# The order of two passes in a mixture of experts: the double pass first, the round of 64 slots last, for experts of 97 to 160 tokens

### What is the reference?

```python
def moe_ffn(h, w_router, b_router, w_gu, b_gu, w_down, b_down):
    logits = (hf @ w_router + b_router).astype(jnp.float32)
    top_vals, top_idx = lax.top_k(logits, TOP_K)        # TOP_K = 4
    gates = jax.nn.softmax(top_vals, axis=-1)
    ...
    def expert_block(args):
        xb, e = args
        gu = xb @ w_gu[e] + b_gu[e]                     # 1024 -> 2 x 1024
        gate = jnp.minimum(gu[:, :D_EXPERT], SWIGLU_LIMIT)
        up = jnp.clip(gu[:, D_EXPERT:], -SWIGLU_LIMIT, SWIGLU_LIMIT)
        glu = gate * jax.nn.sigmoid(SWIGLU_ALPHA * gate)
        return ((up + 1.0) * glu) @ w_down[e] + b_down[e]   # 1024 -> 1024
    ...
    ys = ys.astype(jnp.float32) * row_w[:, None]
    out = jax.ops.segment_sum(ys, row_tok, num_segments=T)
```

### Which lines change?

For an expert of 97 to 160 tokens, the double pass now runs first, with slots 0 to 63 and slots 128 to 159, and the round of slots 64 to 127 runs last. Giving the chunks back and gathering for the next expert follow the last pass, so that they move from the double pass to the round of 64. `rest` names the round whose first 32 slots the double pass takes; `final` says whether a pass is its expert's last. The other three classes of experts run the same passes as before.

```diff
 def passes(rounds):
-    marks = {1: ((0, 4),), 2: ((0, 2),), 3: ((0, 2), (2, 1)), 4: ((0, 1), (1, 1), (2, 1), (3, 1))}[rounds]
-    return [(r, at, u, rounds in (2, 3) and r == rounds - 2) for r, (at, u) in enumerate(marks)]
+    return {1: ((0, None, 0, 4),), 2: ((0, 1, 0, 2),), 3: ((0, 2, 0, 1), (1, None, 2, 2)),
+            4: ((0, None, 0, 1), (1, None, 1, 1), (2, None, 2, 1), (3, None, 3, 1))}[rounds]
+
+
+def ends(few, at, u):
+
+    return at + (u if few is None else 2 * u) == ROUNDS
...
-            def double(e, r, at, u):
+            def double(e, r, rest, at, u, final):
...
                 def few(ks):
                     for k in ks:
                         last = gu_few(k, u)
-                        gu_freed(last, k)
+                        if final:
+                            gu_freed(last, k)
                     return last
...
-                gather(r + 1).then_inc(x_full.sem, u)
+                gather(rest).then_inc(x_full.sem, u)
...
-                pe.wait_ge(pick_ready.sem, pick_ready.at(2, e))
-                gather(0, 0).then_inc(x_full.sem, u)
+                if final:
+                    pe.wait_ge(pick_ready.sem, pick_ready.at(2, e))
+                gather(0 if final else r + 1, 0).then_inc(x_full.sem, u)
...
-                    last.then_inc(*((dn_used.sem, 1) if j < 3 else (y_full.sem, u)))
+                    if j == 3:
+                        last.then_inc(y_full.sem, u)
+                    elif final:
+                        last.then_inc(dn_used.sem, 1)
...
-                for r, at, u, pair in passes(rounds):
-                    if pair:
-                        double(e, r, at, u)
+                for r, rest, at, u in passes(rounds):
+                    if rest is not None:
+                        double(e, r, rest, at, u, ends(rest, at, u))
                     else:
-                        single(e, r, at, u, at + u == R)
+                        single(e, r, at, u, ends(rest, at, u))
...
-            def double(e, at, u):
+            def double(e, at, u, final):
                 to = at + u
-                dve.wait_ge(x_full.sem, x_full.at(R + to, e))
-                select(e + 1).then_inc(pick_ready.sem, 1)
+                if final:
+                    dve.wait_ge(x_full.sem, x_full.at(R + to, e))
+                    select(e + 1).then_inc(pick_ready.sem, 1)
                 wide_hidden(at, u, e)
```

More of the change, by code:

```diff
@@ L1231, in double @@
                 turn_gates(r, 0)
-                turn_gates(r + 1, T).then_inc(sg_full.sem, 2 * u)
+                turn_gates(rest, T).then_inc(sg_full.sem, 2 * u)
                 pe.wait_ge(g_ready.sem, g_ready.at(2 * to, e))
-                pe.wait_ge(pick_ready.sem, pick_ready.at(2, e))
-                gather(0, 0).then_inc(x_full.sem, u)
+                if final:
+                    pe.wait_ge(pick_ready.sem, pick_ready.at(2, e))
+                gather(0 if final else r + 1, 0).then_inc(x_full.sem, u)
                 pe.wait_ge(sg_ready.sem, sg_ready.at(R + at + 2 * u, e))
@@ L1790, in expert @@
             def expert(e, rounds):
-                for r, at, u, pair in passes(rounds):
-                    if pair:
+                for _, rest, at, u in passes(rounds):
+                    if rest is not None:
                         double(e, at, u)
@@ L2308, in expert @@
             def expert(e, rounds):
-                for r, at, u, pair in passes(rounds):
-                    if pair:
-                        double(e, at, u)
+                for _, rest, at, u in passes(rounds):
+                    if rest is not None:
+                        double(e, at, u, ends(rest, at, u))
                     else:
-                        single(e, at, u, at + u == R)
+                        single(e, at, u, ends(rest, at, u))
                 dve.wait_ge(sg_full.sem, sg_full.at(R, e))
```

### What did one profiled run look like?

How to read it: one execution, slowest core, us unless ns; L and a number is a source line. 1 busy time by engine, 2 the same in 40 slices (tenths; PEclk the granted TensorE clock), 3 DMA queues, 4 the chain that set the end, 5 groups by cost and what they waited for, 6 DMA issues and landing times.

```text
span 2095.9 us, 31088 instructions
## 1 busy us (share of the span) xinstructions
PE 2003.0 (96%) x12274; PEld 1303.3 (62%) x12275; DVE 906.1 (43%) x1591; ACT 642.1 (31%) x972; POOL 56.3 (3%) x65
## 2 busy tenths in 40 slices
PE   6998999989999999999999999999999999999999
PEld 4864333323333333333333598889999999799999
DVE  2523122112211221122122367876885549776874
ACT  1422111111111111111111335544664344634653
POOL 0000000000000000000000220000000020000000
PEclk9997999999999999999999999999999999999999
DMA  9785999469999999999999564324564644235553
GB/s 338 280 326 228 423 426 425 183 253 425 426 426 427 428 425 425 426 428 426 425 384 427 205 181 141 121 81 144 179 199 144 184 131 141 81 121 161 183 190 111
DMA packets 186466, 580.51 MB, mean 277 GB/s; under 512 B 21472, under 2 KB 138976, under 8 KB 150400
## 3 DMA queue, kind: packets, MB, share of 16 engines
q1 hardware_dynamic: 186368, 579.08, 71.4%
HBM read 577.74 MB, written 1.31 MB: 276 GB/s over the span
## 4 chain that ended last, share of the span: by engine, by line
PE 72%; DMA 20%; DVE 4%; ACT 2%; issue 1%; SPq 0%; ACTq 0%; DVEq 0%
DMA ring<-in_w_gu 17%; PE bank L1096 15%; PE bank L1104 7%; PE bank L1361 3%; PE bank L817 3%; PE bank L1594 3%; PE bank L1362 3%; PE bank L1363 3%; PE bank L1596 3%; PE bank L1595 3%; PE bank L887 2%; PE bank L1042 2%; PE bank L1056 2%; DMA ring<-in_w_in 2%; PE bank L1610 2%; PE bank L1612 1%
## 5 line engine op out<-in xcount | busy, mean ns | idle before, releaser
L1096 PE MATMUL bank<-ring,heap 128*64 128x512 f32 x2112 | 474.2, 601 | 24.1 <-DMA ring<-in_w_gu 24.1
L1096 PEld LDWEIGHTS bank<-ring,heap 128*64 128x64 f32 x2112 | 146.4, 138 | 330.1 <-issue 281.7
L2249 DVE TENSOR_SCALAR heap<-bank 128x256 f32<-128x256 f32 x66 | 25.0, 420 | 685.3 <-PE bank L1096 685.3
L1104 PE MATMUL bank<-ring,heap 128*64 128x512 f32 x1120 | 249.5, 596 | 0.3 <-DVE heap L2306 0.3
L1747 ACT ACT_TABLE_LOAD x32 | 41.1, 1283 | 500.7 <-DVE heap L2249 500.7
L1594 PE MATMUL bank<-h_hi,w_hi 128*128 128x256 f32 x640 | 182.4, 285 | 4.6 <-DVE w_lo L2576 4.6
L2576 DVE TENSOR_TENSOR w_lo<-ring,w_hi 128x2048 fp32r<-128x2048 f32 (+1 forms) x64 | 142.4, 2226 | 102.5 <-ACT w_hi L1953 102.5
L1361 PE MATMUL bank<-h_hi,w_hi 128*128 128x256 f32 x640 | 185.0, 289 | 1.2 <-DVE w_lo L2381 1.2
L1362 PE MATMUL bank<-h_lo,w_hi 128*128 128x256 f32 x640 | 182.1, 284 | 0.0
L1363 PE MATMUL bank<-h_hi,w_lo 128*128 128x256 f32 x640 | 181.9, 284 | 0.0
L1595 PE MATMUL bank<-h_lo,w_hi 128*128 128x256 f32 x640 | 181.8, 284 | 0.0
(11 more groups left out here) (361 smaller groups left out, 2989.1 us busy)
## 6 DMA issues: line engine op xcount, KB each, us to landing
ring<-in_w_gu SPq DMA_DIRECT2D x128, 2048.0 KB, 20.1
ring<-in_w_down SPq DMA_DIRECT2D x128, 1024.0 KB, 19.0
ring<-in_ffn_w_up SPq DMA_DIRECT2D x44, 1024.0 KB, 7.7
ring<-in_w_in SPq DMA_DIRECT2D x32, 1024.0 KB, 7.9
ring<-in_w_ada SPq DMA_DIRECT2D x24, 1024.0 KB, 10.4
ring<-in_ffn_w_down SPq DMA_DIRECT2D x16, 1024.0 KB, 5.7
ring<-in_w_out SPq DMA_DIRECT2D x8, 1024.0 KB, 5.0
ring<-in_w_in SPq DMA_DIRECT2D x3, 2048.0 KB, 26.9
```

The lines of the kernel that those rows point to most:

```text
L1096: last = mm(psum[g][both[f], :], gu_input(xgT, k), wt[:, g, f, :], start=False, stop=k == DT - 1, skip_group_check=True)
L1104: last = mm(psum[bank][FEW * f:FEW * f + n, :], x[:, o:o + n], wt[:, 512 * f:512 * (f + 1)], start=k == 0, stop=k == DT - 1)
```

### How long did it take before?

| What | Value |
|---|---|
| Time of the profiled execution | 2097.68 us |
| Its span | 2095.9 us |
| Granted TensorE clock, mean | 0.986 |
| PE busy | 2003.0 us (96%) |
| DVE busy | 906.1 us (43%) |
| ACT busy | 642.1 us (31%) |
| Chain that ended last | PE 72%, DMA 20%, DVE 4%, ACT 2%, issue 1% |
| GB/s in slices 7 to 12 of 40 | 425, 183, 253, 425, 426, 426 |
| Weight loads | `in_w_gu` x128 of 2048 KB, `in_w_down` x128 of 1024 KB |

### What did the forecast say?

The prediction took TensorE to set the pace in the one expert with two passes, with unchanged passes and idle times. Its terms summed to 0 us, 2097.7 us again; it forecast 2097.0 us, range 2088.5 to 2101.

### Faster or slower?

Change in run time: +0.17%.

The kernel got slightly slower: 2099.23 us against 2095.05 us (medians of 20 runs each), a ratio of 1.0017 with a 95% interval of 1.0009 to 1.0025. On 2095 us that is 3.6 us, between 1.9 and 5.2; the means of the runs also lie 3.6 us apart, the medians 4.2. The forecast was no change.

What follows compares the result with a forecast made beforehand.

Steps and rivals of the forecast that it cites:

- That the work stays the same: In the expert with two passes, both passes keep their matmuls when swapped, so their sum stays at 79.2 us.
- That the two idle times stay: The 3.78 us and 7.73 us of issue at this expert's ends stay, as both go with entering and leaving rare code.
- That the last chunk lands near 441 us, about as before: Next expert's load: first chunk given back near 411.5 us, then 12.58 MB at 426 GB/s take 29.5 us.
- its strongest way to the slower side: At this expert's exit, code loading queues behind weights; the 7.73 us gap doubles, giving 2105.4 us; chance of slower 0.05.
- The sum itself: Whole kernel: the change adds 0 us, so the time is 2097.7 us again.

### Why the prediction of no change was close, and what it missed

**The main cause.** One expert of the 32 has 97 to 160 tokens, and its class has code of its own. When TensorE leaves this code it stands idle until the next expert's first matmul, which waits for no weights: 7.73 us before the change and 9.82 us after. The change moved the next expert's weight load from 399.27 to 414.07 us, so that weights now stream until 446 us instead of 440 us, through that idle time. In the old order, with the weights made to stream until 446 us as well, the idle time became 13.10 us and the kernel 8.0 us slower (4.8 to 10.9). With the down loads cut to an eighth, so that next to nothing streams there, it was 7.85 us in the old order and 7.60 us in the new one, and no slowdown was left to see (2061.78 against 2060.09 us, with intervals of 8 and 9 us). So late weights beside the exit of the rare code cost the time, and the order of the passes by itself, with little to stream, costs nothing. Of the 2.77 us by which the load after this expert's exit came late, 2.09 us are this idle time; the kernel became 3.6 us slower (1.9 to 5.2).

**That the work stays the same: right.** The prediction held the sum of the two passes at 79.2 us in either order; 79.0 us was measured. It also said rightly that TensorE and not the loading sets the pace inside this expert, so that there was nothing there to win by giving chunks back sooner or later.

**That the two idle times stay: wrong, and this is the step that failed.** The prediction took 3.78 us at the entry and 7.73 us at the exit as fixed prices of rare code. The entry stayed near its value (4.00 us), since weights stream there in both kernels; with the loads cut it was 2.47 and 1.84 us. The exit grew by 2.09 us, to 9.82 us. The prediction also put the clock at the restart at nothing, which cost another 0.55 us (below).

**That the last chunk lands near 441 us, about as before: wrong by some 5 us.** The double pass now runs right behind an idle time, at a granted clock of 0.50 until 363 us, and takes 51.65 us instead of 49.0 us (its first eight gate and up records took 3.68 us; at 388.41 us before, at a granted clock of 1.00, they took 1.94 us). It ends at 409.55 us, not at 406.6 us; the first chunk is asked for at 414.07 us, not 411.5 us. At 426 GB/s the 12.58 MB take 29.5 us, which ends at 443.6 us by that request alone, and the traffic ended near 446 us. That this error made the other is not shown: by the prediction's own 441 us, weights would have streamed 4 us into the idle time at a full rate, and the two code packets came at 441.3 and 442.1 us. The prediction named this very danger, code loading behind streaming weights, as its strongest way to the slower side, but doubled the idle time for it (2105.4 us) and gave it a small chance. The mechanism came true at 2.1 us and not 7.7 us.

**The number: partly luck.** The forecast of 2097.0 us lies only 2.2 us from the measured 2099.23 us, because three runs put the kernel before at 2097.7 us; twenty runs give 2095.05 us. The base was 2.65 us too high, which hid most of the growth that the sum lacked. The sum itself gave 2097.7 us; it gives no reason for the 0.7 us taken off it.

**From 2.1 us to the whole time.** The idle time adds 2.09 us. The expert ends 0.12 us later (436.91 against 436.79 us). The next expert needs 7.15 us instead of 6.60 us from its start to the next request for weights (446.74 to 453.89 us, and 444.52 to 451.12 us before). From 448 to 450 us the granted clock was still 0.50, which is the 1.2 GHz level, where before it averaged 0.77. Together 2.09 + 0.12 + 0.55 = 2.76 us, and the next load is asked for 2.77 us later. From there the delay is handed on: the first weight transfer that TensorE then waits for starts 2.77 us later (600.64 against 597.87 us), and the last expert's output is added 2.92 us later (1184.89 against 1181.97 us). In the old order with late weights the next load came 6.54 us later and that last step 6.37 us later (1188.34 us). Both fit the measured 3.6 us (1.9 to 5.2) and 8.0 us (4.8 to 10.9). Behind the experts the traced executions differ either way: 1.3 of the 2.9 us came back after the change, and with the late weights in the old order 4.3 us more were lost, in the slowest of its nine runs. Nothing above explains these; single executions of one kernel scatter by more (2089.7 to 2098.98 us before).

**Is it code loading?** Packets of the queue that the profile names "instruction" stand inside each of these idle times. The table gives the start of a pair of them, read from narrow windows of the DMA view.

| Kernel | Idle from, us | Pair of packets starts, us into it | From there to the next matmul, us | Idle time, us |
|---|---|---|---|---|
| before | 436.79 | 2.5 | 5.2 | 7.73 |
| after | 436.91 | 4.4 | 5.4 | 9.82 |
| old order, late weights | 437.33 | 7.7 | 5.4 | 13.10 |
| old order, down loads cut | 431.10 | 2.2 | 5.7 | 7.85 |
| new order, down loads cut | 430.28 | 1.9 | 5.7 | 7.60 |

What grew is the time until the code packets start; from them to the next matmul it is 5.2 to 5.7 us in all five. And no such idle time stands between one expert of 64 slots and the next in the same loop (before, the next starts at 473.89 us without any). That makes it code loading as far as rows can show. The Trainium skill has such a mechanism in "Runtime: NRT & Kernel Launch", section "Instruction fetch mechanics": "A taken branch whose target isn't in the current 2-page window forces a DMA fetch of the target page before execution can continue". The trace agrees in that packets of code come before TensorE goes on, with 7.6 to 13.1 us at this exit; that the missed window is the reason, no run here shows. Which engine each packet belongs to can't be read from the profile.

**What stays open.** Each idle time is that of one execution. Weights until 446 us cost 2.1 us behind the round of 64 and 5.4 us behind the double pass. In the second of these a further packet of code falls into the idle time: it starts 1.5 us into it, where in the other four kernels a packet starts 1.1 to 1.3 us ahead of it. Why it came late there was not tried, and neither was what else differs between the two exits.

### What carries over to other kernels?

Where engines branch on data, the way out of a rare branch can be a stretch in which code is loaded, and here its length depended on what else the DMA engines did just then. A buffer given back later can cost time though no engine ever waits for its data: look at what will be streaming when the branch ends. And before working on when buffers come free, ask which stretch waits for them; here none did, so that the change had nothing to win.

### What did the runs show of the hardware that was not expected?

The price of leaving the branch had a floor, and it grew with the weights that streamed beside it. With the DMA engines nearly at rest it was 7.60 and 7.85 us, and a tail of weights over its first 3 us added nothing (7.73 us). With weights through nearly all of it, it was 9.82 us, and with weights through its first 9 us it was 13.10 us. At the entry it was 1.84 and 2.47 us with the down loads cut and 3.78 to 4.00 us with weights streaming. There too it went with a packet of code: this started 0.5 and 0.9 us before the idle time with the loads cut and 0.9 to 1.1 us into it with weights streaming, and TensorE went on 2.7 to 3.0 us after its start in all five kernels.

A few idle microseconds cost clock as well: in all five kernels the granted clock falls to 0.50 within the idle time behind this expert (1.00 until 442 us before, then 0.52 and 0.50), and it is still there when the matmuls start again (0.50 from 444 to 448 us before, 0.77 from 448 to 450 us). The first 64 gate and up records of the next expert take 15.5 to 16.1 us with the full loads, instead of the 13.9 us that they take elsewhere.
